# Six weight slabs of a two-block network laid out in pairs of four k tiles by 512 columns

### What is the reference?

```python
def second_block(x, g_pre_mix, w_in, ...):
    h = _rmsnorm(x, g_pre_mix)
    proj = h @ w_in                       # 512 x 1024 @ 1024 x 8192
    q, k, v, g, u, sv, a_ret, a_sgu = split(proj)   # 512, 512, then six of 1024
    y_ret = retention(q, k, v, g) @ w_ret_o         # 4 heads, v: 256 features of each; (layernorm(o) * silu(g))
    sv = layernorm(gelu(sv))                        # over the 1024 features
    y_sgu = (gelu(u) * spatial_mix(sv)) @ w_sgu_o
    merged = sigmoid(a_ret) * y_ret + sigmoid(a_sgu) * y_sgu
    x = x + _rmsnorm(merged @ w_out, g_post_mix)
    x = x + _rmsnorm(conv_gated_mlp(_rmsnorm(x, g_pre_ffn)), g_post_ffn)
```

### What does the change do?

`weight_half` loads a slab of four k tiles (512 features) by 512 columns; two of them, the upper and the lower half of the features, make what two slabs of 256 columns were. This is done for slabs 0 and 1 of `v` and for all four of `sv`; slabs 2 and 3 of `v` keep their layout and `half_tm`. `wide_tm` goes through the four token tiles of a slab with moving blocks of 512 columns: the first slab of a pair starts four sums in four banks, the second one ends them. `v` of the heads 0 and 1 is now whole before the loop, so that the gate's slabs come a step earlier, and `sv`'s first pair fills the steps 6 and 7. The readers on ScalarE take 512 columns in one instruction. The splits of ScalarE and VectorE go one slab further ahead.

```diff
@@ -94,6 +94,10 @@
 
 def weight_cols(w, c0, n=CW):
     return w[:, c0:c0 + n].rearrange("(k p) c -> p k c", p=P)
+
+
+def weight_half(w, r0, c0):
+    return w[r0:r0 + S, c0:c0 + S].rearrange("(k p) c -> p k c", p=P)
 
 
 def weight_rows(w, r0):
@@ -303,9 +307,11 @@
     slabs += [(D, [w_ple_proj.rearrange("(k p) c -> p k c", p=P)])]
     slabs += [(CW, [weight_cols(w_ple_gate, n * CW)]) for n in range(4)]
     IN2 = len(slabs)
-    slabs += [(CW, [weight_cols(w_in_2, n * CW)]) for n in range(12)]
+    slabs += [(CW, [weight_cols(w_in_2, n * CW)]) for n in range(4)]
+    slabs += [(S, [weight_half(w_in_2, r, D)]) for r in (0, S)]
+    slabs += [(CW, [weight_cols(w_in_2, n * CW)]) for n in range(6, 12)]
     SV = len(slabs)
-    slabs += [(CW, [weight_cols(w_in_2, 4 * D + n * CW)]) for n in range(4)]
+    slabs += [(S, [weight_half(w_in_2, r, 4 * D + n * S)]) for n in range(2) for r in (0, S)]
     BR1 = len(slabs)
     slabs += [(CW, [weight_cols(w, c0 + n * CW)]) for n in range(4) for w, c0 in ((w_ret_o_2, 0), (w_in_2, 5 * D))]
     US = len(slabs)
@@ -401,14 +407,26 @@
             whole(name, ins)
             slab_end[g] = state["whole"]
 
-        def half_tm(g, name, t, b, gelus=None):
+        def wide_tm(g, half, name, t, b, free=None, value=None):
+
+            T.wait_ge(slab_lo, g + 1)
+            hv, lv = (w[g % RING][:, :].rearrange("p (k c) -> p k c", k=HEADS) for w in (w_hi, w_lo))
+            ps = tile[name].ps if half else take(name, b, free, value)
+            for k in range(4):
+                kk = 4 * half + k
+                ins = three(ps[:, :], h_hi[:, kk, chunk[t]], h_lo[:, kk, chunk[t]], hv[:, k, :], lv[:, k, :], kk == 0,
+                            kk == KT - 1, True)
+            if half:
+                whole(name, ins)
+            elif t == TT - 1:
+                passed(("wide", g), ins)
+            slab_end[g] = state["whole"]
+
+        def half_tm(g, name, t, b):
 
             T.wait_ge(slab_lo, g + 1)
             hv, lv = (w[g % RING][:, :].rearrange("p (k c) -> p k c", k=KT) for w in (w_hi, w_lo))
-            if gelus is None:
-                ps = take(name, b)
-            else:
-                ps = take(name, b, sv_gelu, gelus + 2 * t + 2)
+            ps = take(name, b)
             for u in range(2):
                 tok = chunk[2 * t + u]
                 for k in range(KT):
@@ -842,8 +860,9 @@
         two_slabs(IN2, [("rot", n) for n in range(4)], *h_k, h_ready(3), 6, (3, x2[:, 0, :]))
         for n in range(2, 4):
             slab_fm(IN2 + n, [("rot", 2 * n), ("rot", 2 * n + 1)])
-        for t in range(2):
-            half_tm(IN2 + 4, ("v", 0, t), t, 2 + t)
+        for half in range(2):
+            for t in range(TT):
+                wide_tm(IN2 + 4 + half, half, ("v01", t), t, (7, 4, 5, 6)[t])
 
         def ret_prepare(hd):
             q, k = qk[:, hd, :], qk[:, HEADS + hd, :]
@@ -862,8 +881,9 @@
             vc = slice(hd * RDV, (hd + 1) * RDV)
             bs = [take(("ret_kv", hd, b), b, ret_states, hd + 1) for b in (2, 3, 4)]
             T.wait_ge(keys_t, 2 * hd + 2)
-            for t in range(2):
-                T.wait_ge(tile["v", hd, t].free, tile["v", hd, t].value)
+            for t in range(TT if hd < 2 else 2):
+                v = tile[("v01", t) if hd < 2 else ("v", hd, t)]
+                T.wait_ge(v.free, v.value)
             for n, (src, j) in enumerate(((kf, 0), (kf, 1), (kf, 2), (kb, 3), (kb, 2), (kb, 1))):
                 ins = T.matmul(bs[n // 2][:, (n % 2) * RDV:(n % 2 + 1) * RDV], src[:, chunk[j]], v_ret[:, j, vc],
                                start=n % 2 == 0, stop=True, skip_group_check=True)
@@ -903,20 +923,21 @@
             if 1 <= s <= HEADS:
                 ret_pairs(s - 1)
             for t in range(2):
-                b = (7, 4 if s in (0, RET_SLABS - 1) else 0)[t]
-                if s < 3:
-                    half_tm(IN2 + 5 + s, ("v", s + 1, t), t, b)
-                elif s < 7:
-                    half_fm(IN2 + 5 + s, ("g", 2 * (s - 3) + t), t, b)
+                b = (7, 0 if s else 4)[t]
+                if s < 2:
+                    half_tm(IN2 + 6 + s, ("v", s + 2, t), t, b)
+                elif s < 6:
+                    half_fm(IN2 + 6 + s, ("g", 2 * (s - 2) + t), t, b)
                 else:
-                    half_tm(SV, ("sv", 0, t), t, b, 0)
+                    for u in (2 * t, 2 * t + 1):
+                        wide_tm(SV + s - 6, s - 6, ("sv", 0, u), u, (7, 4, 1, 0)[u], sv_gelu, u + 1)
                 if t == 0 and s >= HEADS:
                     ret_gated(s - HEADS)
 
 
-        for s in range(1, 4):
-            for t in range(2):
-                half_tm(SV + s, ("sv", s, t), t, 2 * ((SV + s) % 2) + t, 4 * s)
+        for half in range(2):
+            for t in range(TT):
+                wide_tm(SV + 2 + half, half, ("sv", 1, t), t, (2, 3, 5, 6)[t], sv_gelu, TT + t + 1)
 
         def spatial_weights(n):
 
@@ -1507,6 +1528,7 @@
             ins = V.tensor_scalar(t[:, 0, :], t[:, 0, :], RDK ** -0.5, None, ALU.mult)
         ins.then_inc(decay_tables, 1)
         V.wait_ge(decay_tables, 1)
+        split(IN2 + 6)
 
 
         def table(t, hd):
@@ -1574,27 +1596,27 @@
         for s in range(RET_SLABS):
             if s < HEADS:
                 ret_prepare(s)
-            split(IN2 + 6 + s)
+            split(IN2 + 7 + s)
             if 2 <= s < HEADS + 2:
                 ret_means(s - 2)
             if 1 <= s <= HEADS:
                 ret_state_updates(s - 1)
             if 2 <= s < HEADS + 2:
                 ret_layernorm(s - 2)
-            if 3 <= s < 7:
-                scaled(("g", 2 * (s - 3)), gate[:, 2 * (s - 3), :])
+            if 2 <= s < 6:
+                scaled(("g", 2 * (s - 2)), gate[:, 2 * (s - 2), :])
             if s >= HEADS:
                 ret_gated(s - HEADS)
-            if 3 <= s < 7:
-                scaled(("g", 2 * (s - 3) + 1), gate[:, 2 * (s - 3) + 1, :])
-
-
-        for s in range(4):
-            if s:
-                split(SV + s + 1)
+            if 2 <= s < 6:
+                scaled(("g", 2 * (s - 2) + 1), gate[:, 2 * (s - 2) + 1, :])
+
+
+        for half in range(2):
+            split(SV + 3 + half)
             for n in range(TT):
-                V.wait_ge(sv_gelu, 4 * s + n + 1)
-                ins = V.bn_stats(sv_stats[:, n, s, :], v_ret[:, n, s * CW:(s + 1) * CW])
+                V.wait_ge(sv_gelu, TT * half + n + 1)
+                for s in (2 * half, 2 * half + 1):
+                    ins = V.bn_stats(sv_stats[:, n, s, :], v_ret[:, n, s * CW:(s + 1) * CW])
         V.wait_ge(vector_step, step(ins))
         for n in range(TT):
             ins = V.bn_aggr(ln_mv[:, n, :], sv_stats[:, n, :, :])
@@ -2128,8 +2150,11 @@
         def ret_values(s, t):
             scaled_tm(("v", s, t), v_ret[:, 2 * t:2 * t + 2, s * CW:(s + 1) * CW], 2 * t, ACT.Identity)
 
-        ret_values(0, 0)
-        ret_values(0, 1)
+        split(IN2 + 6)
+        for n in range(TT):
+            t = tile["v01", n]
+            A.wait_ge(psum_ready, t.done)
+            A.activation(v_ret[:, n, 0:S], t.ps[:, :], ACT.Identity, scale=xcol[:, n:n + 1]).then_inc(t.free, 1)
 
 
         def ret_prepare(hd):
@@ -2152,36 +2177,36 @@
                 emptied(("ret_g", n))
                 A.activation(y_hi[:, n, :], gate[:, n, :], ACT.Copy).then_inc(y_hi_done, 1)
 
-        def spatial_values(s, n):
-            t = tile["sv", s, n // 2]
+        def spatial_values(half, n):
+            t = tile["sv", half, n]
             A.wait_ge(psum_ready, t.done)
-            A.activation(v_ret[:, n, s * CW:(s + 1) * CW], t.ps[:, (n % 2) * CW:(n % 2 + 1) * CW],
-                         ACT.Gelu_apprx_tanh, scale=xcol[:, n:n + 1]).then_inc(sv_gelu, 1)
+            A.activation(v_ret[:, n, half * S:(half + 1) * S], t.ps[:, :], ACT.Gelu_apprx_tanh,
+                         scale=xcol[:, n:n + 1]).then_inc(sv_gelu, 1)
 
         for s in range(RET_SLABS):
-            split(IN2 + 6 + s)
+            split(IN2 + 7 + s)
             if 2 <= s < HEADS + 2:
                 ret_layernorm(s - 2)
             if s < HEADS:
                 ret_prepare(s)
             for t in range(2):
-                if s < 3:
-                    ret_values(s + 1, t)
-                elif s < 7:
-                    n = 2 * (s - 3) + t
+                if s < 2:
+                    ret_values(s + 2, t)
+                elif s < 6:
+                    n = 2 * (s - 2) + t
                     emptied(("g", n))
                     A.activation(gate[:, n, :], gate[:, n, :], ACT.Silu).then_inc(gate_silu, 1)
-                else:
+                elif s == 7:
                     spatial_values(0, 2 * t)
                     spatial_values(0, 2 * t + 1)
                 if t == 0 and s >= HEADS:
                     ret_gated(s - HEADS)
 
 
-        for s in range(1, 4):
-            split(SV + s + 1)
-            for n in range(TT):
-                spatial_values(s, n)
+        split(SV + 3)
```

(3 more changed lines are left out.)

### Where does the old version spend its time?

How to read it: one execution, slowest core, us unless ns; L and a number is a source line. 1 busy time by engine, 2 the same in 40 slices (tenths; PEclk the granted TensorE clock), 3 DMA queues, 4 the chain that set the end, 5 groups by cost and what they waited for, 6 DMA issues and landing times.

```text
span 1668.2 us, 18650 instructions
## 1 busy us (share of the span) xinstructions
PE 1625.5 (97%) x7857; PEld 1342.1 (80%) x7857; DVE 876.2 (53%) x1164; ACT 654.7 (39%) x799; POOL 11.7 (1%) x25
## 2 busy tenths in 40 slices
PE   7999999999999999997999999999998999999998
PEld 6777777788888888886798898888886878888887
DVE  6546646574444532256755644455444777766313
ACT  4445757443222321153443433224334444444312
POOL 1000000000000000000000000000000000000000
PEclk9999999999999999999999999999998999999999
DMA  5321010113323322222221232323323223322332
GB/s 163 95 75 52 26 51 26 68 59 126 100 91 101 101 101 86 92 95 101 76 83 55 73 98 85 102 76 101 101 76 101 76 76 101 101 90 88 114 101 76
DMA packets 120274, 144.28 MB, mean 86 GB/s; under 512 B 6009, under 2 KB 109776, under 8 KB 120192
## 3 DMA queue, kind: packets, MB, share of 16 engines
q1 hardware_dynamic: 118768, 139.87, 25.4%
q0 software_dynamic: 1232, 3.16, 0.6%
q10 hardware_dynamic: 192, 0.07, 0.0%
HBM read 140.99 MB, written 2.10 MB: 86 GB/s over the span
## 4 chain that ended last, share of the span: by engine, by line
PE 91%; DVE 4%; ACT 3%; issue 1%; DMA 0%; SPq 0%; DVEq 0%; ACTq 0%
PE bank L373 27%; PE bank L375 27%; PE bank L374 27%; PE bank L885 1%; PE bank L647 1%; PE bank L646 1%; PE bank L665 1%; PE bank L713 1%; DVE slab_lo L1039 1%; ACT slab_hi L1782 1%; PE bank L868 1%; PE bank L694 1%; PE bank L422 1%; PE bank L591 1%; PE bank L708 1%
## 5 line engine op out<-in xcount | busy, mean ns | idle before, releaser
L373 PE MATMUL bank<-h_hi,slab_hi 128*128 128x512 f32 x1192 | 473.4, 397 | 14.7 <-DVE h_lo L1044 5.9
L1039 DVE TENSOR_TENSOR slab_lo<-slab_raw,slab_hi 128x2048 fp32r<-128x2048 f32 x130 | 296.0, 2278 | 337.5 <-ACT slab_hi L1782 337.2
L375 PE MATMUL bank<-h_hi,slab_lo 128*128 128x512 f32 x1192 | 466.8, 392 | 0.0
L374 PE MATMUL bank<-h_lo,slab_hi 128*128 128x512 f32 x1192 | 466.6, 391 | 0.0
L1782 ACT ACTIVATE slab_hi<-slab_raw 128x2048 fp32r<-128x2048 f32 x130 | 246.4, 1896 | 169.6 <-DMA slab_raw<-in_w_down 142.8
L373 PEld LDWEIGHTS bank<-h_hi,slab_hi 128*128 128x128 f32 x1192 | 225.5, 189 | 68.7 <-issue 14.5
L374 PEld LDWEIGHTS bank<-h_lo,slab_hi 128*128 128x128 f32 x1192 | 225.6, 189 | 47.5 <-issue 1.4
L375 PEld LDWEIGHTS bank<-h_hi,slab_lo 128*128 128x128 f32 x1192 | 225.3, 189 | 47.7
L1081 DVE TENSOR_TENSOR tmp<-bank,x_rstd_rows 128x512 f32<-128x512 f32 x98 | 66.7, 687 | 99.4 <-PE bank L375 99.2
L373 PE MATMUL bank<-slab_hi,h_hi 128*128 128x256 f32 x320 | 91.8, 287 | 0.0
L375 PE MATMUL bank<-slab_hi,h_lo 128*128 128x256 f32 x320 | 90.5, 283 | 0.0
(11 more groups left out here) (406 smaller groups left out, 2170.6 us busy)
## 6 DMA issues: line engine op xcount, KB each, us to landing
slab_raw<-in_w_in SPq DMA_DIRECT2D x40, 1024.0 KB, 4.9
slab_raw<-in_w_up SPq DMA_DIRECT2D x33, 1024.0 KB, 5.1
slab_raw<-in_w_down SPq DMA_DIRECT2D x22, 1024.0 KB, 4.9
slab_raw<-in_w_gate SPq DMA_DIRECT2D x11, 1024.0 KB, 5.1
slab_raw<-in_w_o SPq DMA_DIRECT2D x4, 1024.0 KB, 5.0
slab_raw<-in_w_ple_gate SPq DMA_DIRECT2D x4, 1024.0 KB, 4.9
slab_raw<-in_w_ret_o SPq DMA_DIRECT2D x4, 1024.0 KB, 5.0
slab_raw<-in_w_sgu_o SPq DMA_DIRECT2D x4, 1024.0 KB, 5.1
```

What stands on the lines that cost most here:

```text
L373: T.matmul(ps, a_hi, b_hi, start=start, stop=False, skip_group_check=skip)
L374: T.matmul(ps, a_hi, b_lo, start=False, stop=False, skip_group_check=skip)
L375: return T.matmul(ps, a_lo, b_hi, start=False, stop=stop, skip_group_check=skip)
L1039: V.tensor_tensor(w_lo[j][:, 0:n], raw[j][:, 0:n], w_hi[j][:, 0:n].bitcast(F32), ALU.subtract).then_inc(slab_lo, 1)
```

### How fast was the old version?

| what | value |
|---|---|
| median of 3 runs | 1670.34 us |
| the profiled execution: its own time, its span | 1669.57 us, 1668.2 us |
| TensorE (PE) busy | 1625.5 us, 97%, 7857 matmuls |
| weight loads (PEld) busy | 1342.1 us, 80% |
| VectorE (DVE) busy | 876.2 us, 53% |
| ScalarE (ACT) busy | 654.7 us, 39% |
| DMA | 144.28 MB, mean 86 GB/s |
| chain that ended last | PE 91%, DVE 4%, ACT 3%, issue 1% |
| matmuls of 512 columns on lines 373 to 375 (`three`) | mean 391 to 397 ns each for the largest groups |
| matmuls of 256 columns on lines 373 to 375 | 3 x 320, mean 283 to 287 ns each |

### Faster or slower?

The edit hardly moved the run time (-0.21%).

The changed kernel takes 1666.19 us (median of 12 runs, 1662.81 to 1667.44). The kernel before, run again beside it, takes 1669.9 us (12 runs, 1666.61 to 1672.74). The ratio is 0.9979, with a 95% interval of 0.9971 to 0.9987: some 3.5 us faster, between 2.2 and 4.8.

The account below looks back on a forecast made before the run. The prediction took TensorE to bound the kernel where the change acts. From 1670.3 us it took 3.9 us for pace and 0.2 us for waits, giving about 1666.3 us, range 1665.0 to 1667.9.

Parts of the forecast that it names:

- 3.9 of pace: Six slabs of values and gate inputs: 512-column blocks replace pairs of 256, each slab winning 0.65 us, 3.9 us in all.
- TensorE bounds this stage, so its pace goes into the end: From first slab of values to end of gate inputs, TensorE waits only 1.0 us, so its pace sets the end.
- The pace is the distance of starts, not the duration: In the changed slabs, starts lie 0.227 us apart for 512 columns, 0.120 for 256; durations of 390 and 285 ns overlap.
- The waits give 0.2 us: Before a head's scores, one of two 0.5 us ScalarE copy stops becomes a 0.3 us VectorE wait, winning 0.2 us.
- The rival: At three pairs, late sums crowd copies, splits and retention work: stops of about 1.5 us each, 1671 us; no separate chance.
- the surplus: In the changed slabs, two matmuls of 256 columns cost 0.240 us, some 13 ns more than one of 512.

### Why was the prediction right?

The kernel became about 3.7 us faster by the medians (1669.9 to 1666.19 us) and 3.5 us by the ratio (0.9979, interval 0.9971 to 0.9987), because 288 of 7857 matmuls are gone and each of them had cost TensorE 13 ns beyond its moving columns. Forecast were 1666.3 us, with a range of 1665.0 to 1667.9 us.

The mechanism was right. That forecast and measurement agree to 0.1 us is partly luck: the forecast took 1670.3 us as the time before and a win of 4.1 us (3.9 of pace and 0.2 of waits, which adds up to 1666.2 and not to 1666.3 us), while the kernel before, run again, took 1669.9 us and the win was 0.4 to 0.6 us smaller. The chance of 0.74 went to a win of over 0.2%; the measured one is 0.21%, with an interval of 0.13 to 0.29%, so on which side of that line it lies is not settled.

- **TensorE bounds this stage, so its pace goes into the end.** This holds. From the first matmul of `v` to the first one behind `sv` it waits for 0.98 us of 173.83 before and 0.84 us of 169.92 after, and the page's chain is 91% TensorE in both.
- **The pace is the distance of starts, not the duration.** By durations, two blocks of 256 columns (2 x 285 ns) against one of 512 (390 ns) would have promised 288 x 0.18 = 52 us. By starts it was 13 ns for each pair of blocks, 3.8 to 3.9 us in all. Measured: 3.77 us less busy time in the stretch from the first matmul of `v` to the first one behind `sv`. With the new layout, order and banks kept and only the blocks cut back to 256 columns, the busy time was 172.79 us, that of before (172.85 us), and the kernel took 1669.66 us, that of before as well (1669.75 us beside it). With the last two slabs alone changed in the kernel before, and no step moved, their stretch went from 40.39 to 39.14 us, a third of the win. This makes the number of matmuls the cause, and neither the layout nor the moved steps.
- **The waits give 0.2 us.** 0.14 us in the trace: one stop of 0.49 us for ScalarE's copy became one of 0.35 us for VectorE's read of a gate tile. The forecast put the new stop at some 0.3 us without a row for it.
- **The rival: the four sums of a pair end late and crowd their readers, a stop of 1.5 us at each pair.** No row stood behind that price, and no such stop is in the trace. The sums of a pair end 2.7 us apart, a copy takes 0.69 us, and ScalarE idles for 2.0 us between them.
- **What the surplus is was not said, and counting it for each matmul is only part of the truth.** It goes with the width of the stationary operand. With 128 stationary columns a matmul goes at 0.227 us for 512 moving columns, 0.120 for 256 and 0.1115 for 128. With 64 stationary columns, half of the results left out, it goes at 0.113 us for 256 and 0.060 for 128. The price of a moving column comes out of these paces: 256 more cost 0.107 us (0.227 - 0.120), and with 64 stationary columns 128 more cost 0.053 us (0.113 - 0.060), both 0.42 ns a column at a granted clock of 1.00, the 2.4 GHz level. What is left is a surplus of 13 ns for 512 and 256 columns with a stationary operand of 128 columns, and of 7 ns with one of 64. With 128 moving columns on 128 stationary ones a floor takes its place. Matmuls with 128 stationary columns and a single moving one, elsewhere in the kernel, start 0.111 us apart as well, so the floor is not made by moving columns or written results; by exclusion, it is the load of the stationary operand. Whether the 13 ns are the load's too, or come with the rows of results, which halve with the stationary columns, is not shown. The forecast could not miss by this, as it only compared 512 with 256 at the same stationary width; a constant applied to 128 columns would have been off by 51 us.

The Trainium skill's page "TensorE: Matmul & The Clock Gate", section "LDWEIGHTS (loading the stationary operand)", gives the load as its columns over 1.2 GHz, which is 107 ns for 128 and 53 ns for 64. The traces agree roughly: at 128 stationary columns the floor is 0.1115 us, 5 ns above the page's figure, and a load's duration falls from 192 to 134 ns for 64 columns less, 58 ns where the page gives 53. The durations themselves are longer than the page's figures, and the pace of 0.060 us with 64 stationary and 128 moving columns does not test the 53 ns, as the moving columns alone take as long. The same page of the Trainium skill, section "Back-to-back issue gap", gives columns over 2.4 GHz plus 2.5 ns for isolated matmuls, 109 ns for 256 and 216 ns for 512. The traces here, with a load ahead of every matmul, show 120 and 227 ns; by the page's figures the change would have won an estimated 288 x 2.5 ns = 0.7 us.

### What carries over to other kernels?

When every matmul brings its own stationary operand, count matmuls as well as columns: here each cost 13 ns beside its columns, with 128 stationary columns. So a thousand blocks of 512 columns, a whole PSUM bank here, are worth an estimated 13 us where each replaces two half blocks. Blocks of 128 columns cost far more: on 128 stationary columns they went no faster than one in 0.11 us, hardly faster than blocks of 256. Read TensorE's price from the distance of starts in a gapless run, never from durations that overlap. Where the whole time scatters by more than the effect, measure between two instructions that bracket the changed work.

### What was not expected of the hardware?

The surplus of a matmul beside its moving columns does not shrink when the moving block grows from 256 to 512 columns, with 128 stationary columns (13 ns at both), but it halves with the width of the stationary operand: 13.1 ns at 128 and 6.6 ns at 64 stationary columns, with 256 moving columns. No other width was measured. Half of the stationary columns at 256 moving columns win as much busy time (172.79 to 169.05 us in the stretch) as half of the matmuls do (to 169.08 us), but they do half of the work. And 128 moving columns with a stationary operand of 128 are hardly faster than 256: 0.1115 against 0.120 us, which made that kernel 59 us slower than before.
